# Cached sample keys transposed by a DMA instead of by TensorE, with new places for the sample pieces

**Trace summary.** One profiled execution on the slowest core, in us unless ns is written; L12 is line 12 of the kernel. 1 busy time (PEld: TensorE's weight loads), 2 busy tenths in 40 slices (PEclk: granted clock), 3 DMA queues, 4 the chain that ended last, 5 costly groups with the idle time before them and its releaser, 6 DMA issues.

```text
span 2094.1 us, 45630 instructions; the slowest of 8 cores (2086.3 to 2094.1 us)
## 1 busy us (share of the span) xinstructions
PE 2005.8 (96%) x16910; PEld 1109.8 (53%) x16910; DVE 1011.0 (48%) x1889; ACT 1177.4 (56%) x2250; POOL 212.7 (10%) x295
## 2 busy tenths in 40 slices
PE   4999999999999999998898999999999999999998
PEld 2666666665666566665455444444444444444444
DVE  3666666665556646666454533333332423332322
ACT  3677777668888898887788432323232323232322
POOL 3232222321011101100000000000000000000000
PEclk9999999999999999999999999999999999999999
DMA  9633333325355555631449724040504050313111
GB/s 290 178 108 109 102 102 102 110 89 122 72 102 102 114 102 114 108 73 62 118 112 185 149 74 102 16 126 16 126 2 119 21 118 24 87 55 86 51 39 46
DMA packets 138740, 200.70 MB, mean 96 GB/s; under 512 B 76896, under 2 KB 97696, under 8 KB 137632
## 3 DMA queue, kind: packets, MB, share of 16 engines
q1 hardware_dynamic: 97680, 162.13, 25.7%
q0 software_dynamic: 40848, 35.66, 12.4%
HBM read 164.39 MB, written 60.49 MB: 107 GB/s over the span
## 4 chain that ended last, share of the span: by engine, by line
PE 88%; DVE 4%; ACT 3%; issue 2%; DMA 2%; SPq 1%; DVEq 0%; ACTq 0%
PE ps L989 22%; PE ps L976 21%; PE ps L963 12%; PE ps L785 10%; PE ps L1007 7%; PE ps L776 5%; PE ps L878 5%; DMA s_S32s<-sg 2%; ACT s_PT L1036 2%; PE ps L1012 1%; PE ps L912 1%; DVE s_accS L1494 1%; PE ps L757 1%; PE ps L889 1%; PE ps L868 0%
## 5 line engine op out<-in xcount | busy, mean ns | idle before, releaser
L1036 ACT ACTIVATE s_PT<-ps,s_k_btab 128x1024 bf16<-128x1024 f32 (+1 forms) x544 | 568.3, 1085 | 97.1 <-PE ps L1007 77.4
L976 PE MATMUL ps<-s_fT,s_Wup 128*128 128x512 bf16 (+1 forms) x2304 | 455.2, 359 | 2.6 <-ACT s_rst L1191 1.3
L989 PE MATMUL ps<-s_Wdn,s_upT 128*128 128x512 bf16 (+1 forms) x2112 | 457.3, 379 | 0.1
L963 PE MATMUL ps<-s_KV,s_PT 128*128 128x130 bf16 x4224 | 340.1, 224 | 21.3 <-DVE s_accS L1494 20.1
L976 PEld LDWEIGHTS ps<-s_fT,s_Wup 128*128 128x128 bf16 x2304 | 209.2, 98 | 245.9 <-issue 5.5
L989 PEld LDWEIGHTS ps<-s_Wdn,s_upT 128*128 128x128 bf16 (+1 forms) x2112 | 207.4, 98 | 248.3
L1191 ACT ACTIVATE s_rst<-ps 128x512 f32<-128x512 f32 (+1 forms) x288 | 158.5, 555 | 283.8 <-PE ps L976 277.3
L963 PEld LDWEIGHTS ps<-s_KV,s_PT 128*128 128x128 bf16 x4224 | 250.8, 99 | 125.7 <-issue 120.1
L1554 DVE TENSOR_TENSOR s_upT<-s_rst 128x512 bf16<-128x512 f32 (+1 forms) x288 | 182.6, 639 | 246.7 <-ACT s_rst L1191 245.8
L785 PE MATMUL ps<-s_Win,s_hT 128*128 128x512 bf16 (+1 forms) x1056 | 245.8, 381 | 5.6 <-POOL s_Win L1611 4.8
L1205 ACT ACTIVATE s_rst<-ps 128x512 f32<-128x512 f32 (+1 forms) x66 | 39.4, 597 | 329.5 <-PE ps L989 329.5
(11 more groups left out here) (168 smaller groups left out, 1791.6 us busy)
## 6 DMA issues: line engine op xcount, KB each, us to landing
s_xin<-xp SPq DMA_DIRECT2D x32, 512.0 KB, 4.0
s_x1r<-x1s SPq DMA_DIRECT2D x32, 512.0 KB, 5.3
s_xres<-x1s SPq DMA_DIRECT2D x32, 512.0 KB, 5.2
yp<-s_yf SPq DMA_DIRECT2D x32, 512.0 KB, 2.9
s_wst<-win SPq DMA_DIRECT2D x5, 2048.0 KB, 27.7
s_xre<-xp SPq DMA_DIRECT2D x19, 512.0 KB, 4.1
x1s<-s_xre SPq DMA_DIRECT2D x19, 512.0 KB, 3.3
kp<-s_kf SPq DMA_DIRECT2D x32, 256.0 KB, 3.7
```

Of the source, the lines that this page charges most:

```text
L963: ins = pe.matmul(bank[6 + qt][:, s * VW:(s + 1) * VW], lhsT=pt[:, s, q0:q0 + 128], rhs=Vat(h, 2 * m + t), start=m == 0 and t == 0 and s == 0,
L976: ins = pe.matmul(bank[b][:, 0:ntk], lhsT=Wup[:, kc, c_ * 128:(c_ + 1) * 128], rhs=fT[gp % 2][:, kc, 0:ntk], start=kc == 0, stop=kc == 7, ...
L989: ins = pe.matmul(bank[b][0:nt, :], lhsT=upT[:, c_, kk * 128:kk * 128 + nt], rhs=Wdn[c_ // 8][:, c_ % 8, n * 512:(n + 1) * 512], start=c_ ...
L1036: act.activation(out=PT[n % NPT][:, :, 0:w], in_=ps[:, 2 + 2 * sl:4 + 2 * sl, 0:w], func=AF.Exp, bias=C["btab"][:, bi:bi + 1])._wait_ge(S[ ...
```

**Starting point.**

| | us |
|---|---|
| median of 3 runs | 2098.89 (2094.71 to 2101.47) |
| profiled execution, its own time | 2095.65 |
| span of its slowest core | 2094.1 (cores: 2086.3 to 2094.1) |
| TensorE busy in the span | 2005.8 (96%) |
| ScalarE / VectorE busy | 1177.4 (56%) / 1011.0 (48%) |
| first and last transpose of cached keys (L889) starts at | 507.4 / 928.5 |

**Computes.**

```python
def diff_attend(q, k, v, q_pos, k_pos, lam, slopes):
    s1 = jnp.einsum('bqhd,bkhd->bhqk', q[..., :DIFF_DH], k[..., :DIFF_DH]) * scale
    s2 = jnp.einsum('bqhd,bkhd->bhqk', q[..., DIFF_DH:], k[..., DIFF_DH:]) * scale
    ...
    p = jax.nn.softmax(s1 + bias, axis=-1) - lam * jax.nn.softmax(s2 + bias, axis=-1)
    return jnp.einsum('bqhk,bkhv->bqhv', p, v.astype(jnp.float32))
# in layer_forward, sample streams:
        keys = jnp.concatenate([past_k.astype(kd.dtype), kd], axis=1)
        vals = jnp.concatenate([past_v.astype(vd.dtype), vd], axis=1)
        ...
        o_d = diff_attend(qd, keys, vals, q_pos, k_pos, lam, slopes)
    o_d = rms(o_d, g_subln) * (1.0 - lam_init)
    o = jnp.concatenate([o_g.reshape(B, T, W_V_G), o_d.reshape(B, T, W_V_D)], axis=-1).astype(x.dtype)
    x = x + rms(o @ w_out, g_post_mix)
```

**Patch.** The events `SK1` and `SK2` are gone, on TensorE and on VectorE. In their place SyncE issues one DMA transpose a piece (`SKD`), from `ksb` to `kTs`, after the piece's keys have landed and the scores of the piece before are done. `SKD` of the next piece stands behind the exponentials of this one, and `SS` is placed at least 10 attention steps behind its `SKD`, `SP` at least 3 steps behind its `SX`; while a sample event is not yet due, projection events are taken in its place, and when there are none, no filler is placed in that step.

```diff
@@ sample_jobs
-        ev = [("SK1", m), ("SK2", m)]
-        if m > 0:
-            ev.append(("SP", m - 1))
-        jobs.append(ev + [("SS", m), ("SX", m)])
+        ev = [("SP", m - 1)] if m > 0 else []
+        ev += [("SS", m), ("SX", m)]
+        if m < 15:
+            ev.append(("SKD", m + 1))
+        jobs.append(ev)
@@
+PROJ_EVENTS = ("W0", "W1", "W2", "WB", "WC")
+KEYS_AHEAD = 10
+PROBS_AHEAD = 3
+
+
+def next_piece(cur, n, ready):
+
+    want = [e[0] in PROJ_EVENTS for e in cur]
+    first = {w: want.index(w) for w in (True, False) if w in want}
+    if False in first and n < ready.get(cur[first[False]][0:2], 0):
+        del first[False]
+    return cur.pop(min(first.values())) if first else None
@@ timeline
+    at_step(24, ("SKD", 0))
...
+    ready = {("SS", 0): 24 + KEYS_AHEAD}
...
-                ev = cur.pop(0)
+                ev = next_piece(cur, n, ready)
+                if ev is None:
+                    done = max(done, target - 0.6)
+                    break
                 done += ev[4]
                 tl.append(ev)
+                if ev[0] == "SKD":
+                    ready[("SS", ev[1])] = n + KEYS_AHEAD
+                if ev[0] == "SX":
+                    ready[("SP", ev[1])] = n + PROBS_AHEAD
@@ TensorE
-            elif kind in ("SK1", "SK2"):
-                m = o
-                if kind == "SK1":
-                    pe.wait_ge(S["ks%d" % (m % 2)], 16 * (m // 2 + 1))
-                k0 = 0 if kind == "SK1" else 2
-                for kk in range(2):
-                    for h in range(4):
-                        ins = pe.transpose(bkb[b][:, kk * 4 + h, :], ksb[m % 2][:, k0 + kk, h * 128:(h + 1) * 128], ident[:, :])
-                full(ins, b)
             elif kind == "SS":
                 m = o
-                freed(pe, ("SK1", m))
-                freed(pe, ("SK2", m))
+                pe.wait_ge(S["skt"], 16 * (m + 1))
@@ VectorE
-            elif kind in ("SK1", "SK2"):
-                m = o
-                k0 = 0 if kind == "SK1" else 2
-                if m >= 1 and kind == "SK1":
-                    done(dve, ("SS", m - 1))
-                dve.tensor_copy(kTs[:, k0:k0 + 2, :, :].rearrange("p a h n -> p (a h) n"),
-                                bkb[b][:, :, :])._wait_ge(gfull[b], c + 1).then_inc(gfree[b], 1)
@@ SyncE
+            elif kind == "SKD":
+                m = o
+                sp.wait_ge(S["ks%d" % (m % 2)], 16 * (m // 2 + 1))
+                if m >= 1:
+                    done(sp, ("SS", m - 1))
+                sp.dma_start_transpose(out=kTs[:, :, :, :].rearrange("p a h n -> p (a h) n"),
+                                       in_=ksb[m % 2][:, :, :].rearrange("p a n -> p (a n)")).then_inc(S["skt"], 16)
```

More of the change, by code:

```diff
@@ L124 @@
 SUBS = {"W1": 4, "W2": 4, "SP": 2}
-COST = {"KV": 0.45, "U": 0.45, "F": 0.25, "O": 0.7, "W0": 0.5, "W1": 0.435, "W2": 0.435, "SK1": 0.45, "SK2": 0.45,
-        "SS": 0.5, "SP": 0.45, "SSN": 0.5, "SPN": 0.45, "UP": 1.73, "DN": 6.9}
+COST = {"KV": 0.45, "U": 0.45, "F": 0.25, "O": 0.7, "W0": 0.5, "W1": 0.435, "W2": 0.435, "SS": 0.5, "SP": 0.45, "SSN": 0.5, "SPN": 0.45, "UP": 1.73, "DN": 6.9}
 def expand(events):
@@ L413 @@
 BANKED = ("T", "A", "C", "KT", "U", "U2", "F", "KV", "O", "W0", "W1", "W2", "QK", "V", "R", "Q2", "K2", "V2",
-          "SK1", "SK2", "SS", "SP", "SSN", "SPN", "UP", "DN")
+          "SS", "SP", "SSN", "SPN", "UP", "DN")
 def bank_table(tl):
@@ L450 @@
     + ["prep", "aprep", "pprep", "vone"]
-    + ["ks0", "ks1", "vs0", "vs1", "sadd", "sexp", "sacc", "szero", "adone", "se", "scrw", "scrr", "sfs", "gst", "gpst", "qm"]
+    + ["ks0", "ks1", "skt", "vs0", "vs1", "sadd", "sexp", "sacc", "szero", "adone", "se", "scrw", "scrr", "sfs", "gst", "gpst", "qm"]
     + ["x1l", "fss", "fln", "fr", "fxn", "ftd0", "ftd1", "gpo", "gpf", "u", "xl", "dss", "dsum", "dln", "dr", "dy", "yst"]
```

**Estimate beforehand.** TensorE was taken to bound the stretch from about 500 to 930 us, busy 416.6 of 430 us. About 16 us freed, with 4 to 5 us given back, meant a net gain of about 12 us: 2086.5 us, range 2073 to 2101.

**Outcome.** Run time went up by 0.56%.

The kernel with the change took 2113.08 us (median; lowest 2108.22), beside 2099.57 us for the kernel before in the same comparison: a ratio of 1.0056, 95% interval 1.0034 to 1.0078, so it is slower by about 0.6%.

A forecast was written before the change was run, and what follows sets the result against it.

The forecast's parts named there:

- Removing 256 transposes frees about 16 us of TensorE, all on the critical path.: In the TensorE-bound stretch, about 500 to 930 us: 32 batches of eight transposes, about 0.5 us each, leave the path.
- Some 4 to 5 us come back in steps where ScalarE limits.: Some 45 attention steps without filler, limited by ScalarE and engine hand-over, give back about 0.1 us each.
- the wait for the accumulator copy might shorten: VectorE loses 21.9 us of copies, which may shorten the value matmuls' 5.9 us wait for the accumulator copy.
- The net gain of about 12 us: Whole kernel: expected gain after some of the freed TensorE time comes back; 0.66 chance of over 0.3% faster.
- The transfers land within their ten steps.: New DMA transposes must land within some 12 us; 5 to 12 us expected when undisturbed.
- The way in which the time was to end on the other side: 512 KB transposes take 15 to 20 us; 16 score pieces each hold TensorE about 2 us; near 2106 us; slower 0.14.
- The other pieces fill their steps as before, only with some 45 steps left empty.: Attention stretch: fill rate per step stays unchanged, so removed filler turns some 45 steps into steps without filler.

**Why the prediction was wrong.**

The main cause of the slowdown is the new places of the other filler pieces, not the DMA transposes. With the DMA transposes and every other piece at its old step the kernel took 2088.53 us, against 2098.46 us for the kernel before beside it; the change took 2113.08 us. The same transfers are thus worth -9.9 us (ratio 0.9956), and the places about +21 us by the ratios (1.0056 against 0.9956), +24.6 us by the medians.

The forecast was 2086.5 us, faster, within 2073 to 2101. Step by step:

- *Removing 256 transposes frees about 16 us of TensorE, all on the critical path.* Nearly held, a little too high. In the comparison that moves nothing else, TensorE's busy time from the first to the last attention exponential fell from 658.7 to 646.7 us (mean of the eight cores), which is about 12 us.
- *Some 4 to 5 us come back in steps where ScalarE limits.* About right in size: TensorE's idle time in the same stage rose by 3.1 us, from 47.6 to 50.7, and on core 0 its waits for exponentials from 6.1 to 9.8 us. That the wait for the accumulator copy might shorten was not borne out (20.9 and 20.2 us). The net gain of about 12 us that followed from these two steps is, within some 2 us, what the kernel with the old places gives: 9.9 us.
- *The transfers land within their ten steps.* Held but for the longest. They landed in 5.0 us at the median, 14.2 at most, and no wait of TensorE in the attention stage is put down to them, on any core. The way in which the time was to end on the other side, a late transpose at each score piece, did not happen. Its price was also added up wrongly: 16 waits of 2 us against a gain of 12 us give about 2119 us from 2098.9, not 2106.
- *The other pieces fill their steps as before, only with some 45 steps left empty.* This is the step that failed. The removed pieces were counted as work only, and no longer as distance. When they go, most of the pieces behind them move up, by as much as 17 steps, and what VectorE and ScalarE do behind them meets the work of the attention's heads. The sum had no term for this. From the first to the last exponential TensorE's idle time, as the mean of the eight cores (from the start of the first exponential to that of the last), is 47.6 us before, 50.7 with the transfers at the old steps, and 68.2 in the change. On core 0 the waits that grew over the stage are those for the accumulator copy (20.9 to 28.9 us) and for the exponentials (6.1 to 14.6), and less so for the copy of the transposed attention output (11.0 to 13.5). The wait for the accumulator copy is 20.2 to 20.9 us in both kernels with the old steps and 27.7 to 29.7 us in all four with the pieces moved up, among them one in which TensorE transposes the keys.

How one such wait arises was followed in the changed kernel. VectorE's update of an output row stands one step ahead of the end of a head and waits for a statistic that ScalarE makes behind three exponentials; the copy that frees the accumulator stands behind it, and TensorE waits 2.87 us. With the old steps the copy comes first. That all of the growth arises in this way was not shown.

Which part of the reordering does it? With the removed pieces at zero in the table of costs, and no lead of 10 and 3 steps, the kernel took 2109.28 us, nearly all of the loss. So moving up suffices. The leads change which wait it is (between 500 and 975 us, 11.0 us for the sample exponentials without them, 8.7 us for the copied attention output with them), but hardly the sum. In the changed kernel a third step between the output's transposes and the matmuls that need them, in which all fillers pause, took it from 2113.08 to 2097.94 us (13 us by the ratios). Over the stage the waits of these matmuls fell by 15.9 us, and those for exponentials grew by 7.1 us. So more than half of the loss can be won back by one distance, and the old order does without it: with mostly two steps there the kernel with the transfers took 2088.53 us.

The clock is a smaller part. In the changed kernel a wait of 2.87 us is followed by 6.4 us at a mean granted clock of 0.52, nearly all at the 1.2 GHz level. But of the 20.0 us by which the attention stage is longer than with the old places (717.4 against 697.3 us, mean of the eight cores), 17.5 us are TensorE's idle time, and only the other 2.5 us can be slower matmuls. The clock does account for most of the difference among the cores, and the time of the kernel is that of the slowest. The four longer cores took 6.8 us more for the stage than the four shorter ones, 5.3 us of it busy time of TensorE for the same work, at mean clocks of 0.986 to 0.988 against 0.988 to 0.991. What the places would cost at a constant clock was not measured by itself.

With the keys transposed by TensorE at places chosen in the new order, the kernel took about 2141 us, and TensorE idled for 79.2 us of the stage on core 0, against 44.7 us before with the same work. That agrees with the places as the cause, though part of it belongs to where the two batches were put.

**What to carry to other kernels.**

Where several in-order engines run from one list of pieces, a filler piece is also a distance: take its work out first and leave its slot empty, time that, and only then close the gap. A table of costs that paces fillers by TensorE's time alone does not see that a projection's follow-up, a sample's exponentials and the end of a head fall on the same VectorE and ScalarE steps; look for the engine that frees the accumulator, and keep anything that itself waits from standing ahead of it. A sum of removed busy time is a forecast only for a change that leaves the rest in place.

**What the runs showed of the hardware.**

A transfer of 512 KB with transpose, between two places on the chip, landed in 5.0 us at the median, while the 256 KB ones of the MLP took 6.2 us in the same execution, so the larger were not the slower ones; why was not tested. SyncE's issue of one took 2.5 us at the median, up to 8.9 us, where the issue of a plain 512 KB load took 0.33 us, and the kernel with the 16 of them moved 33,277 more DMA packets (172,017 against 138,740). The key loads beside them did not clearly suffer: their median landing went from 6.9 to 5.5 us on core 0, from 5.5 to 7.2 on core 5 and from 5.9 to 5.8 on core 7.
